# A transformer block with a routed expert table: where the dense-key spread of the second token half stands

### What does this kernel compute?

```python
def peer_ffn(xn, w_q, keys1, keys2, u_tab, v_tab):      # tables of 16384 x 2048
    def chunk(xc):                                       # 128 tokens
        q = (xc @ w_q).reshape(TOKEN_CHUNK, N_PEER_HEADS, 2, PEER_HALF)
        s1 = jnp.einsum('chd,hnd->chn', q[:, :, 0], keys1)
        s2 = jnp.einsum('chd,hnd->chn', q[:, :, 1], keys2)
        v1, i1 = lax.top_k(s1, PEER_TOPK)                # 16 of 128
        v2, i2 = lax.top_k(s2, PEER_TOPK)
        top, pos = lax.top_k(cand, PEER_TOPK)            # cand: v1 + v2, all 256 pairs
        e = i1[pos // 16] * N_KEYS + i2[pos % 16]        # 8 heads x 16 experts a token
        g = jax.nn.softmax(top, axis=-1)
        ug = jnp.take(u_tab, e, axis=0)
        act = jax.nn.gelu(jnp.einsum('chkd,cd->chk', ug, xc))
        vg = jnp.take(v_tab, e, axis=0)
        return jnp.einsum('chk,chkd->cd', g * act, vg)
    return lax.map(chunk, xt)
```

### What was edited?

The hots of half 1 start one add earlier: hot g stands ahead of add 2 + g. `SPREAD_AT` is given by a formula over expert numbers: 66, 66, 67, 67, 68, 68, 68, 68, 69, 69, 70, 70, 71, 71, 71, 71. `turn_keys(1)` follows PE row 66 where it followed 64. On ACT the Gelu of half 1 follows diagonal 66 (was 64) and the copy of the keys diagonal 67 (was 66). `SPREAD_ROW` becomes 72 (was 71), so 40 rows are left between the dense products (were 41). Lines of the changed kernel are four lower than before from the tables on.

```diff
-HOT_AT = [3 + 1 * _g for _g in range(HOTS)]
-SPREAD_AT = [max(_n for _n, _j in enumerate(ADD_ROWS) if ROW_AT["v", 0, _j] <= ROW_AT[("v",) + VEC_ROWS[_m]] + 1)
-             for _m in HOT_AT]
+SPREAD_AT = [sum(j < P // 2 + _g // 2 + 3 for j in ADD_ROWS) for _g in range(HOTS)]
 SPREAD_ROW = SPREAD_AT[-1] + 1
...
@@ PE
-                if n == P // 2:
+                if n == 66:
                     turn_keys(1)
...
@@ ACT
-                if n == P // 2:
+                if n == 66:
                     act.wait_ge(sem("dots_ready"), 3)
                     A(PACT[:, P:2 * P], PACT[:, P:2 * P], ACT.Gelu).then_inc(sem("gelu_ready"), 1)
-                if n == P // 2 + 2:
+                if n == 67:
                     keys_evac(1)
...
@@ DVE
             for n, (tt, j) in enumerate(VEC_ROWS):
-                if n in HOT_AT:
-                    hot(1, HOT_AT.index(n))
+                if 2 <= n < 2 + HOTS:
+                    hot(1, n - 2)
```

### Where does the old version spend its time?

One profiled execution on the slowest core, in us unless ns is written; L12 is line 12 of the kernel. 1 busy time (PEld: TensorE's weight loads), 2 busy tenths in 40 slices (PEclk: granted clock), 3 DMA queues, 4 the chain that ended last, 5 costly groups with the idle time before them and its releaser, 6 DMA issues.

```text
span 2621.8 us, 22941 instructions
## 1 busy us (share of the span) xinstructions
PE 2176.4 (83%) x8446; PEld 1476.0 (56%) x8446; DVE 2088.1 (80%) x2609; ACT 575.0 (22%) x866; POOL 1116.9 (43%) x641
## 2 busy tenths in 40 slices
PE   8999999896004666778788878899989999899997
PEld 5877558555001222344543333369878887788886
DVE  6886797988997997897997766789875689777666
ACT  3054110100000000000000000133534444544343
POOL 0000004555586678867577667630265640000000
PEclk9999999998557888898798989899999999999998
DMA  9663879999999999999899999988853458777552
GB/s 378 267 257 131 340 283 384 384 421 422 410 422 421 391 409 420 420 416 415 326 335 384 389 373 377 363 300 305 335 193 129 166 205 351 289 297 288 193 201 104
DMA packets 126975, 845.15 MB, mean 322 GB/s; under 512 B 22507, under 2 KB 23019, under 8 KB 25195
## 3 DMA queue, kind: packets, MB, share of 16 engines
q0 software_dynamic: 79776, 513.13, 49.0%
q1 hardware_dynamic: 43344, 308.04, 30.9%
q10 hardware_dynamic: 3744, 22.52, 2.2%
HBM read 909.36 MB, written 2.10 MB: 348 GB/s over the span
## 4 chain that ended last, share of the span: by engine, by line
PE 47%; DVE 20%; DMA 16%; POOL 11%; issue 5%; ACT 1%; DVEq 0%; POOLq 0%; ACTq 0%; SPq 0%
PE psum L894 22%; DMA W<-in_peer_u,W 5%; DMA W<-in_peer_v,HT 5%; PE psum L1177 4%; PE psum L1012 4%; DVE W L2424 4%; POOL W L774 3%; PE psum L850 3%; PE psum L826 3%; DVE X L2568 3%; DVE early_rows L2424 3%; POOL W L776 3%; POOL early_rows L774 2%; PE psum L1211 2%; DMA early_rows<-in_peer_u,W 2%
## 5 line engine op out<-in xcount | busy, mean ns | idle before, releaser
L1177 PE MATMUL psum<-W,HT 128*128 128x512 f32 x568 | 315.7, 707 | 310.4 <-ACT HT L1672 176.5
L894 PE MATMUL psum<-split,hi 128*128 128x512 f32 x1664 | 514.8, 390 | 2.3 <-DVE split L2076 2.0
L1177 PEld LDWEIGHTS psum<-W,HT 128*128 128x128 f32 x568 | 124.4, 229 | 488.1 <-issue 486.4
L2424 DVE CUSTOM_DVE_ANT_0 W<-W,XN 128x2048 f32<-128x2048 f32 x148 | 335.0, 2291 | 62.8 <-DMA W<-in_peer_u,W 60.2
L1465 ACT ACTIVATE split<-ring 128x1024 fp32r<-128x1024 f32 x272 | 282.5, 1057 | 404.7 <-PE psum L894 289.9
L776 POOL DMA_INDIRECT W<-in_peer_v,HT x173 | 312.0, 1804 | 111.2 <-issue 48.8
L894 PEld LDWEIGHTS psum<-split,hi 128*128 128x128 f32 x1664 | 311.5, 188 | 68.1 <-issue 2.2
L2076 DVE TENSOR_TENSOR split<-ring,split 128x1024 fp32r<-128x1024 f32 x206 | 247.1, 1225 | 123.5 <-ACT split L1465 122.5
L774 POOL DMA_INDIRECT W<-in_peer_u,W x148 | 249.3, 1685 | 164.9 <-DVE W L2424 65.6
L2568 DVE SCALAR_TENSOR_TENSOR X<-W,X 128x2048 f32<-128x2048 f32 x102 | 241.4, 2366 | 90.0 <-DMA W<-in_peer_v,HT 87.4
L2424 DVE CUSTOM_DVE_ANT_0 early_rows<-early_rows,XN 128x2048 f32<-128x2048 f32 x108 | 244.5, 2291 | 43.0 <-DMA early_rows<-in_peer_u,W 41.8
(11 more groups left out here) (408 smaller groups left out, 3482.1 us busy)
## 6 DMA issues: line engine op xcount, KB each, us to landing
ring<-in_ada SPq DMA_DIRECT2D x54, 1024.0 KB
ring<-in_odd SPq DMA_DIRECT2D x48, 1024.0 KB
ring<-in_peer_v SPq DMA_DIRECT2D x24, 1024.0 KB
XN<-in_ada POOLq DMA_DIRECT2D x19, 1024.0 KB, 6.9
ring<-in_w_out SPq DMA_DIRECT2D x16, 1024.0 KB
ring<-in_pq SPq DMA_DIRECT2D x16, 1024.0 KB
ring<-in_c_v SPq DMA_DIRECT2D x16, 1024.0 KB
ring<-in_c_k SPq DMA_DIRECT2D x16, 1024.0 KB
```

The costliest lines, as they stand in the source:

```text
L894: m = nc.tensor.matmul(dst, lhs, rhs, start=(k == 0 and b == 0 and not (features and i % 2)), stop=(k == KD - 1 and b == 2 and not (featur ...
L1177: m = nc.tensor.matmul(o[0][c], DIAG[n % DIAGS], row[:, 512 * c:512 * c + 512], start=(n == 0), stop=False)
L2424: V.tensor_tensor_reduce(out=row, in0=row, in1=xn3[:, tt, :], scale=1.0, scalar=0.0, op0=ALU.mult, op1=ALU.add, accum_out=PACT[:, c:c + 1])\
```

### How long did it take before?

| what | value |
|---|---|
| median of 3 runs | 2627.34 us (2623.63 to 2631.81) |
| the profiled execution | 2623.63 us, span 2621.8 us |
| PE, PEld busy | 2176.4 us (83%), 1476.0 us (56%) |
| DVE busy | 2088.1 us (80%) |
| POOL, ACT busy | 1116.9 us (43%), 575.0 us (22%) |
| mean granted clock of PE | 0.917 of full speed |
| bytes of all queues | 845.15 MB, mean 322 GB/s |
| chain that ended last | PE 47%, DVE 20%, DMA 16%, POOL 11%, issue 5%, ACT 1% |

### What was predicted before the run?

DVE was taken to bound the changed stretch, transfers what follows. Waits of 17.0, 10.1, 1.8 and 14.4 sum to 43.3, less 0.8 about 42.4 us slower: 2669.7 us, 8 in 10 range 2655 to 2691.

### Faster or slower?

Slower: a run takes 1.6% more time than it did.

The changed kernel takes 2671.5 us in the median of 4 runs (2664.8 to 2673.2), the kernel before 2627.3 (2623.6 to 2631.8): a ratio of 1.0163, interval 1.0139 to 1.0187, or 44.2 us slower. The prediction was 2669.7, 42.4 us slower than the median shown then. The profiled execution took 2668.32 us with a span of 2666.5, which is 44.7 above the span before.

What follows compares the result with a forecast made beforehand.

Steps and rivals of the forecast that it cites:

- hot 0 waits: DVE's first hot of half 1 stands still for the keys, turned only after PE rows 326 and 329: 17.0 us.
- hot 6 waits: Second wait: DVE needs spread 4, which stands behind PE row 338, issued once row 328 is added: 10.1 us.
- hot 14 waits: Fourth wait: DVE needs spread 12, which stands behind PE row 350, issued once row 340 is added: 14.4 us.
- sum of waits: DVE's four waits in the hots' stretch: 43.3 us, less 0.8 already lost there before.
- The four chains: DVE's waits for the keys and behind PE rows 338, 341 and 350: 17.0, 10.1, 1.8 and 14.4 us.
- The check by PE's end point: PE ends dense product 1 at 1404.7 where before the same work ends at 1362.0: 42.7 us later.
- The landing taken at 6.5: Time from POOL's issue of rows 338, 341 and 350 to landing, with an empty queue: 6.5 us each.
- the third wait: DVE's hot 10 needs spread 8, which stands behind PE row 341, issued once row 331 is added: 1.8 us.
- Rival 1: Only the keys are late, the other three waits vanish: loss about 17 us, 2644; chance 0.09.
- Rival 2: Lost transfers cost more, with landings at the median: loss 68 us, 2695; chance of more than 68, 0.04.
- Rival 3: PE's earlier rows free places earlier, up to 3.3 us back: 2624, no change; chance 0.07 together with Rival 4.
- Rival 4: The 400 us behind the hots run at 422 GB/s, giving back 48 us: 2622; chance 0.07 together with Rival 3.

Runs made afterwards that it cites:

- e1: The changed kernel with key turn, Gelu and key copy of half 1 back where they were before; 2662.5 us, ratio 1.0148 to the kernel before.
- e4: The kernel before with only the hots one add earlier; 2628.2 us, ratio 1.0011.
- e2: The kernel before with the key turn behind PE row 66, spreads moved only as far as that forces; 2646.5 us, ratio 1.0077.
- f2: The kernel before with the hots of half 1 ahead of every second add, spreads by its own rule; 2615.8 us, ratio 0.9956.
- f4: The kernel before with the hots of half 1 ahead of every fourth add, spreads by its own rule; 2616.0 us, ratio 0.9959.
- e5: The changed kernel with the turn behind row 65 and the spread formula one lower; 2645.0 us, ratio 1.0066 to the kernel before.

### Why the prediction came out, point by point

| step | predicted | in the trace after |
|---|---|---|
| row 326 landed | 1266.2 | 1267.0 |
| row 329 landed | 1272.7 | 1273.5 |
| hot 0 waits | 17.0 | 17.6 |
| row 338, issue to PE's start | 6.5 | 6.7 |
| PE's row 338 | 5.3 | 6.4 |
| hot 6 waits | 10.1 | 11.5 |
| row 341, issue to PE's start | 6.5 | 5.8 |
| hot 10 waits | 1.8 | 1.3 |
| row 350, issue to PE's start | 6.5 | 6.5 |
| hot 14 waits | 14.4 | 14.3 |
| any other hot | 0 | 0.4 (hot 4) |
| sum of waits | 43.3 | 45.0 |
| PE's end of dense product 1 | 1404.7 | 1418.8 |
| start of the work behind the row stage | +42.4 | +44.3 |
| the whole | +42.4 | +44.2 |

The four chains were the right ones, and nothing else of size held DVE. The largest miss in them is PE's row 338: I took 5.3 us for a row after idle time from the rows before, and at a granted clock of 0.55 it was 6.4; in the wait of hot 6 that is 1.1 of 1.4. Hot 4, which I had waiting for nothing, waits 0.4, as spread 2 ends late behind row 332, which took 5.7 us at a clock of 0.64.

The check by PE's end point failed. The prediction has PE and DVE shifted alike, with dense product 1 done at 1404.7. It was done at 1418.8, because row 362 had first to be waited for:

```profile
1405.14 6.75 PE L1173 MATMUL psum<-early_rows,HT 128*128 128x512 f32 x8 [9.09 <-DMA early_rows<-in_peer_v,HT]
...
1415.16 3.60 PE L1207 MATMUL psum<-ring,XN 128*128 128x512 f32 x8
```

The prediction had this wait at nothing. PE was some 57 us behind the kernel before at this point and DVE 43 after its last hot; the row stage still ended only 44.3 later, so the wrong step cost the number nothing.

Row 329 landed within 0.8 us of the prediction, but not in the way that was costed, which had the bytes of one row follow those of another at the rate of the whole core. From 1260 to 1280 the core moved 4.7 MB (the windows above), and almost none of it after 1274. So nearly all bytes of rows 330 to 332, 2.35 MB, had moved when row 329 landed at 1273.5, and of the eleven rows issued up to 332, 8.6 MB, an estimated 2.3 MB had moved before row 321 landed at 1255.8. The two errors about offset each other, so the match of this landing, and with it that of 17.0 against 17.6, is in part luck. The landing of row 332, issued at 1263.03, and the window of the last 6 us ahead of it:

```profile
DMA to landing us min/median/max: 16.8/16.8/16.8
1274.00:1280.00 6.00, 3.49 (x11) 1.53 (x9) 1.81 (x4) 1.18 (x3) 0.00 (x0) 1.00 0.07 26
```

The landing taken at 6.5, near the shortest of 5.7 to 20.2 and far from the median of 11.8, was the choice on which most hung (three terms). The reason given, an empty queue, holds roughly: the DMA share in 1280 to 1370 was 0.52, and the three rows took 5.8 to 6.7 us. The issues were not all a unit of 4.21 us apart, as the prediction has it (340 came 4.6 us behind 338, with 339 between them), and the 5.8 of row 341 lies just outside the 6 to 7 it named. The fit in the Trainium skill ("DMA: Bandwidth & Descriptors", Anatomy of one DMA — SWDGE path) gives an estimate of 3.8 us for such a row. The rows here differ from it: the shortest of 256 gathers took 5.3. The sum by it would be nearer 35 than the 34 that the prediction names, as the third wait, 1.8, can't lose 2.7. No run splits that time into POOL's descriptor work and the transfer.

The share of each part, from e1 to e4: the late keys alone cost 21, the late spreads alone 25, the early hots alone 3 (-0.3 to 5.8); the parts aren't a sum, since keys and spread 0 wait for the same row 329 (e1: taking the turn back is worth only 7). Rival 1 (only the keys) is out by the trace, where hots 6 and 14 wait 11.5 and 14.3 behind rows that DVE's adds held back, and by e2, which has the late keys alone and costs 21 where the whole costs 44. Rival 2 needed landings at the median; they took 5.8 to 6.7. Rival 3 would have needed row 329 by 1258; it landed at 1273.5. Rival 4 is out by the window behind: 373 against 371 GB/s. The gain that a fuller stage can give was to be had in the hots' stretch (f2).

The prediction left one thing unsaid that the runs show: it read the 291 GB/s of the earlier trace rows only as what bounds the stretch. The same rows, with DVE busy for 67.7 of 70 us and the DMA share at 0.83 against 0.96 behind it, already hinted that the hots stood too close together, which f2 to f4 then showed.

### What carries over to other kernels?

Where one engine's work waits for a tile that comes through a ring of places, find the position whose use frees that place, and count the steps from there to the waiter; if the freeing step stands only a few steps ahead of the waiter on the same engine, the price is the whole round (issue, landing, use), and it can go away in one jump when the order moves by a step, as in e5. Take the landing from the nearest rows for the load that there will be, not the median. And where a busy engine frees the places of a transfer-bound stage, spread its other work over the stage, where it would wait anyway.

### What did the runs show of the hardware?

The same eight matmul records of a row (four matmuls of 128x512 in float32) took 3.67 us at a granted clock of 1.00, 2.4 GHz, and longer the more of the row ran at 0.50, 1.2 GHz: 5.17 at 0.69, 5.43 at 0.66, 5.74 at 0.64, 6.36 at 0.55. Three windows, each cut around one row: in the kernel before (3.67 us, after 1.53 us of idle time), in the changed kernel (row 338), and in e2 (row 338, with no idle time in front):

```profile
1246.60:1250.30 3.70, 3.67 (x8) 1.44 (x8) 1.64 (x3) 0.00 (x0) 3.09 (x3) 1.00 1.02 421
1307.00:1313.00 6.00, 6.00 (x8) 2.55 (x9) 0.00 (x0) 0.00 (x0) 0.00 (x0) 0.55 0.55 206
1323.10:1329.60 6.50, 6.50 (x11) 2.84 (x12) 6.40 (x8) 0.78 (x2) 2.25 (x2) 0.56 0.50 154
```

So the clock orders the rows, and the idle time just in front of a row doesn't. In the changed kernel the clock was 0.50 from 1262 to 1266, where PE stood idle, and 1.00 from 1272, after row 326 had run. In e2 it was 0.57 from 1310 to 1323, where PE did small spread matmuls with short pauses, busy for 10.9 of 13 us. Over 1260 to 1330 it was 0.68 in the changed kernel and 0.80 before. The Trainium skill ("TensorE: Matmul & The Clock Gate", Part 1: The HAM clock gate) has the clock set by how busy PE has been recently. The fall in the idle stretch and the rise behind row 326 agree with that; for the stretch of spreads in e2 no run here tells what made it fall.

A gather took 5.4 us from issue to landing into an empty queue (row 333), 5.3 at the shortest and 5.8 to 6.7 to PE's start in the three that counted here, about half of the median of all 256.

A landing can come long after nearly all bytes have moved. Row 332 landed 16.8 us after its issue, and in its last 6 us the core moved 26 GB/s at a DMA share of 0.07. That is about one busy engine of the 16, as an estimate from the share; it fits a row that counts as landed only when the last engine is done, which no run tests.
